# Transposes by DMA from the fourth tile on, weight copies stored over five tiles, and the first half of the values' projection moved to the front

### Which function is being tuned?

```python
h = rms_norm(x, g_pre)
u, v, z_a, q, f, inp, z_b, a_a, a_b = split(h @ w_in)          # 9 x 1024 columns
y_a = (spatial_gating(gelu(u), gelu(v)) * silu(z_a)) @ w_branch_a
forget = lb + (1 - lb) * sigmoid(f)
o = hgrn2_chunked(silu(q) / sqrt(128), 1 - forget, log(forget), inp)   # 8 heads, state of 128 x 128
y_b = (rms_norm(o, hgrn_norm_g) * silu(z_b)) @ w_branch_b
merged = sigmoid(a_a) * y_a + sigmoid(a_b) * y_b
x = x + rms_norm(merged @ w_out, g_post)
e = p @ w_ple
return x + rms_norm(e * sigmoid(x @ w_ple_gate + b_ple_gate), g_ple)
```

### What was edited?

From tile 3 on (tile 2 for x1) the turns are transposing DMA transfers of 128 x 1024 bf16 from SBUF to SBUF, issued by SyncE between its weight loads; TensorE and ScalarE leave out theirs. The tile of the keys gets a layout in which a block of 128 tokens lies together, and the head norm's weight is applied in place after the transfer. A weight block is stored as its bf16 copy in one of the first five tiles instead of the first two (3, 5, 7, 8 and 3 blocks instead of 11, 13 and 2), and is read as float32 and cast until then: 22, 23, 18, 11 and 3 casts in tiles 0 to 4 instead of 22, 15 and 2. In tile 0 the first half of the values' projection (INP) runs ahead of F and starts with the first 128 tokens; the first statistics and loads go block by block.

```diff
 
     def TB(b):
         return PB[b][:, :].bitcast(BF16)
+
+    def by_dma(g):
+        return g >= DMA_TILE
+
+    def x1_by_dma(g):
+        return DMA_TILE - 1 <= g < NT - 1
+
+    def n_dma(g):
+        return 16 * (g - DMA_TILE + 1)
+
+    def n_dma_x1(g):
+        return 16 * (g - DMA_TILE + 2)
+
+    def by_chunk(ap):
+        return ap.rearrange("p (c t) -> p c t", c=NB)
 
     def st_x(g, k):
...
     stream = []
     for g in range(NT + 1):
         new, old = g < NT, g > 0
-        if new:
+        if new and not old:
+            stream += [BLK_INP] + two(BLK_F) + [BLK_INP + 1]
+        elif new:
             stream += two(BLK_F)
         if old:
             stream += two(BLK_WO)
-        if new:
+        if new and old:
             stream += two(BLK_INP)
         if old:
             stream += two(BLK_WG)
     uses = {}
     for i, b in enumerate(stream):
         uses.setdefault(b, []).append(i)
-    stored_at = {b: u[min(b % 2, len(u) - 1)] for b, u in uses.items()}
+    store_tiles = (
+        (BLK_U, BLK_AA, BLK_WB),
+        (BLK_WO, BLK_Q, BLK_ZA, BLK_V, BLK_WA),
+        (BLK_F + 1, BLK_INP, BLK_WG, BLK_ZB, BLK_U + 1, BLK_AB, BLK_WB + 1),
+        (BLK_F, BLK_WO + 1, BLK_INP + 1, BLK_Q + 1, BLK_ZA + 1, BLK_V + 1, BLK_AA + 1, BLK_WA + 1),
+        (BLK_WG + 1, BLK_ZB + 1, BLK_AB + 1),
+    )
+    stored_at = {}
+    for g, blks in enumerate(store_tiles):
+        for b in blks:
+            u = uses[b]
+            stored_at[b] = u[min(g - (1 if b >= BLK_WO else 0), len(u) - 1)]
 
     def is_cast(i):
         return i <= stored_at[stream[i]]
...
             m.then_inc(s_full[b], 1)
 
         def tr_h(g, tb):
+            if by_dma(g):
+                return
             pe.wait_ge(s_hn, 4 * g + tb + 1)
...
                 m.then_inc(s_full[b], 1)
 
         def kv(g, c):
-            wait_evac(("KT", g, c))
+            if by_dma(g):
+                pe.wait_ge(d_KT[c], n_dma(g))
+            else:
+                wait_evac(("KT", g, c))
             wait_evac(("INP", g, c, 0))
...
             m.then_inc(s_full[b], 1)
 
         pe.wait_ge(d_a, 16 * 2)
+        tr_h(0, 0)
+        tr_h(0, 1)
+        i, w = next_block()
         for tb in range(NB):
-            tr_h(0, tb)
+            wait_evac(("hT", 0, tb))
+            token_major_half("INP", 0, hT, 0, tb, w)
+            if tb + 2 < NB:
+                tr_h(0, tb + 2)
+        wdone[i] = fill[("INP", 0, 3, 0)]
...
                 if g == 1:
                     pe.wait_ge(d_k, 16 * 2)
                 for tb in range(NB):
-                    wait_evac(("x1T", g - 1, tb))
+                    if x1_by_dma(g - 1):
+                        pe.wait_ge(d_x1T[tb], n_dma_x1(g - 1))
+                    else:
+                        wait_evac(("x1T", g - 1, tb))
                     for half, w in ((0, w0), (1, w1)):
...
                 def during_wb(n):
                     if nxt and n == 1:
                         tr_h(g + 1, 3)
-                for c in range(NB):
-                    wait_evac(("obT", g, c))
+                pe.wait_ge(s_ob, 4 * g + 4)
                 feature_major("WB", g, obT, during_wb)
 
...
             dve.wait_ge(s_evac[b], n)
 
         def h_norm(g, tb):
-            k = 4 * g + tb
-            if tb == 0:
-                dve.wait_ge(s_xr, g + 1)
-            if k >= 2:
-                b, n = fill[("hT", (k - 2) // 4, (k - 2) % 4)]
-                dve.wait_ge(s_full[b], n)
+            if g == 0:
+                dve.wait_ge(s_xr, tb + 1)
+            elif tb == 0:
+                dve.wait_ge(s_xr, g + NB)
+            if tb >= 2:
+                if by_dma(g):
+                    dve.wait_ge(d_hT[tb - 2], n_dma(g))
+                else:
+                    b, n = fill[("hT", g, tb - 2)]
+                    dve.wait_ge(s_full[b], n)
             dve.scalar_tensor_tensor(out=hx[tb % 2][:, :], in0=X[g % 2][:, tb, :], scalar=st_x(g, 2)[:, tb:tb + 1],
...
             m.then_inc(s_on, 1)
 
         def ev_o(g, c):
-            b = full(("obT", g, c))
-            dve.tensor_tensor(out=obT[:, :, c * 128:(c + 1) * 128], in0=TB(b).rearrange("p (a b) -> p a b", a=8),
-                              in1=hgF.unsqueeze(2).broadcast_to([128, 8, 128]), op=ALU.mult).then_inc(s_evac[b], 1)
+            ob = obT[:, :, c * 128:(c + 1) * 128]
+            if by_dma(g):
+                dve.wait_ge(d_oT[c], n_dma(g))
+                src = ob
+            else:
+                b = full(("obT", g, c))
+                src = TB(b).rearrange("p (a b) -> p a b", a=8)
+            m = dve.tensor_tensor(out=ob, in0=src, in1=hgF.unsqueeze(2).broadcast_to([128, 8, 128]), op=ALU.mult)
+            m.then_inc(s_ob, 1)
+            if not by_dma(g):
+                dve.wait_ge(s_ob, 4 * g + c + 1)
+                dve.sem_inc(s_evac[b], 1)
 
         def gate_product(g, p):
...
             rsqrt(st_o(c, 2), st_o(c, 1), 8).then_inc(s_or, 1)
 
         cast_load(0)
-        pool.wait_ge(d_x[0][2], 16)
         cast_load(1)
         pool.wait_ge(s_cD, 3)
-        x_rsqrt(0)
+        first_x_rsqrt(0)
+        first_x_rsqrt(1)
         cast_load(2)
+        first_x_rsqrt(2)
+        first_x_rsqrt(3)
         cast_load(3)
...
                 r = g * TT + tb * 128
                 sp.dma_start(out=y_d[r:r + 128, :], in_=X[g % 2][:, tb, :]).then_inc(d_y[tb], 16)
 
-        load_x(0)
+        def turn_h(g, tb):
+            if g < NT and by_dma(g):
+                b, n = fill[("AB", g - 1, 7)]
+                sp.wait_ge(s_full[b], n)
+                sp.wait_ge(s_hn, 4 * g + tb + 1)
+                sp.dma_start_transpose(out=hT[:, :, tb * 128:(tb + 1) * 128],
+                                       in_=hx[tb % 2][:, :]).then_inc(d_hT[tb], 16)
+
+        def turn_x1(g, tb):
+            if x1_by_dma(g):
+                sp.wait_ge(s_x1b, 4 * g + tb + 1)
+                sp.dma_start_transpose(out=x1T[:, :, tb * 128:(tb + 1) * 128],
+                                       in_=hx[tb % 2][:, :]).then_inc(d_x1T[tb], 16)
+
+        def turn_k(g, c):
+            if by_dma(g):
+                sp.wait_ge(s_KF, 4 * g + 4)
+                if c >= 2:
+                    b, n = fill[("kv", g, c - 2, 1)]
+                    sp.wait_ge(s_full[b], n)
+                sp.dma_start_transpose(out=KTr[c % 2][:, :].rearrange("p (j d) -> p j d", j=8),
+                                       in_=KF[:, c, :, :].rearrange("p j t -> p (j t)")).then_inc(d_KT[c], 16)
+
+        def turn_o(g, c):
+            if by_dma(g):
+                sp.wait_ge(s_on, 4 * g + c + 1)
+                sp.dma_start_transpose(out=obT[:, :, c * 128:(c + 1) * 128], in_=szb[:, c, :]).then_inc(d_oT[c], 16)
+
+        sp.dma_start(out=X[0][:, 0, :], in_=x_d[0:128, :]).then_inc(d_x[0][0], 16)
         sp.dma_start(out=gpre_b[:, :], in_=gpre_d).then_inc(d_a, 16)
         sp.dma_start(out=ident[:, :], in_=ident_d).then_inc(d_a, 16)
+        for tb in range(1, NB):
+            sp.dma_start(out=X[0][:, tb, :], in_=x_d[tb * 128:(tb + 1) * 128, :]).then_inc(d_x[0][tb], 16)
         for dst, src in ((X[1][:, 0, 640:656], lbl_d), (X[1][:, 0, 0:512], wsT_d), (X[1][:, 0, 512:640], triu_d),
                          (X[1][:, 1, 0:512], bs_d)):
             sp.dma_start(out=dst, in_=src).then_inc(d_s, 16)
...
             new, old, nxt = g < NT, g > 0, g + 1 < NT
             n_blk = (22 if new else 0) + (4 if old else 0)
             for k in range(n_blk):
+                if k == 1 and new:
+                    turn_h(g, 2)
+                if k == 2 and new:
+                    turn_h(g, 3)
+                if new and old:
+                    if k == 8:
+                        turn_x1(g - 1, 0)
+                        turn_x1(g - 1, 1)
+                        turn_x1(g - 1, 2)
+                    if k == 9:
+                        turn_x1(g - 1, 3)
+                    if k == 10:
+                        turn_k(g, 0)
+                        turn_k(g, 1)
+                    if k == 15:
+                        turn_k(g, 2)
+                    if k == 17:
+                        turn_k(g, 3)
+                    if k == 19:
+                        turn_o(g, 0)
+                    if k == 21:
+                        turn_o(g, 1)
+                    if k == 23:
+                        turn_o(g, 2)
+                    if k == 25:
+                        turn_o(g, 3)
                 if not is_cast(i):
                     load_w(i)
                 if i >= 2 and is_stored(i - 2):
...
                     if g == 0:
                         sp.wait_ge(s_evac[fill["wsum"][0]], fill["wsum"][1])
                     load_x(g + 1)
+            turn_h(g + 1, 0)
+            turn_h(g + 1, 1)
         for tb in range(NB):
             sp.wait_ge(d_y[tb], 16 * NT)
 

...
```

More of the change, by code:

```diff
@@ L28 @@
 BLK_WA, BLK_WB, BLK_WO, BLK_WG = 18, 20, 22, 24
+DMA_TILE = 3
 def build(nseq, T):
@@ L95, in build @@
     QF = sb("QF", [128, 8, TT], BF16)
-    KF = sb("KF", [128, 8, TT], BF16)
```

(69 more changed lines are left out.)

### Where does the old version spend its time?

How to read it: one execution, slowest core, us unless ns; L and a number is a source line. 1 busy time by engine, 2 the same in 40 slices (tenths; PEclk the granted TensorE clock), 3 DMA queues, 4 the chain that set the end, 5 groups by cost and what they waited for, 6 DMA issues and landing times.

```text
span 3312.3 us, 58465 instructions; the slowest of 8 cores (3295.5 to 3312.3 us)
## 1 busy us (share of the span) xinstructions
PE 3210.0 (97%) x18657; PEld 1589.3 (48%) x18657; DVE 1824.6 (55%) x2940; ACT 1733.6 (52%) x3597; POOL 702.3 (21%) x797
## 2 busy tenths in 40 slices
PE   6878999999999999999999999999999999999996
PEld 3434444545454454544545454454544545454453
DVE  3445455665545665555665555665555665555654
ACT  5425446365553745546465563755546465553642
POOL 0112122221221212222121222212221121222213
PEclk9989999999999999999999999999999999999998
DMA  9995876345353533545345453543536345353432
GB/s 199 196 197 148 229 202 211 131 154 181 140 182 146 186 143 140 184 144 190 140 145 182 148 182 141 179 149 136 193 137 198 136 141 186 146 189 140 169 128 77
DMA packets 86551, 541.71 MB, mean 164 GB/s; under 512 B 10096, under 2 KB 10352, under 8 KB 29680
## 3 DMA queue, kind: packets, MB, share of 16 engines
q1 hardware_dynamic: 78048, 492.10, 42.1%
q0 software_dynamic: 8208, 45.88, 8.7%
HBM read 523.00 MB, written 60.82 MB: 176 GB/s over the span
## 4 chain that ended last, share of the span: by engine, by line
PE 90%; DMA 7%; issue 1%; ACT 1%; DVE 1%; POOL 1%; SPq 0%; POOLq 0%; DVEq 0%; ACTq 0%
PE ps_PB L254 50%; PE ps_PB L264 31%; DMA s_wslot<-wblk 4%; PE ps_PB L271 3%; DMA wsc<-s_wslot 2%; PE ps_PB L393 2%; PE ps_PB L338 1%; PE ps_PB L328 1%; DMA s_wslot<-wsc 1%; PE ps_PB L330 1%; PE ps_PB L312 1%; DMA s_X<-x 1%; PE ps_PB L297 0%; PE ps_PB L299 0%; POOL s_stat L1050 0%
## 5 line engine op out<-in xcount | busy, mean ns | idle before, releaser
L254 PE MATMUL ps_PB<-s_hT,s_wslot 128*128 128x512 bf16 x6144 | 1384.5, 380 | 9.6 <-DMA s_wslot<-wblk 4.3
L254 PEld LDWEIGHTS ps_PB<-s_hT,s_wslot 128*128 128x128 bf16 x6144 | 589.5, 98 | 679.5 <-issue 21.6
L264 PE MATMUL ps_PB<-s_wslot,s_hT 128*128 128x512 bf16 x3072 | 703.4, 381 | 13.9 <-DMA s_wslot<-wblk 13.9
L264 PEld LDWEIGHTS ps_PB<-s_wslot,s_hT 128*128 128x128 bf16 x3072 | 293.3, 98 | 338.9 <-issue 19.7
L1050 POOL TENSOR_TENSOR s_stat<-s_stat,s_neghalf 128x1 f32<-128x1 f32 (+2 forms) x272 | 270.2, 994 | 44.7 <-POOL s_stat L1091 13.3
L819 DVE TENSOR_TENSOR s_Am<-ps_PB,s_trim 128x512 bf16<-128x512 f32 x128 | 82.4, 686 | 351.6 <-PE ps_PB L299 351.6
L264 PE MATMUL ps_PB<-s_wslot,s_vx 128*128 128x512 bf16 x1024 | 244.5, 382 | 8.1 <-DMA s_wslot<-wblk 8.1
L264 PE MATMUL ps_PB<-s_wslot,s_gz 128*128 128x512 bf16 x1024 | 227.8, 384 | 20.1 <-DMA s_wslot<-wblk 17.4
L610 ACT ACTIVATE s_A<-ps_PB 128x512 f32<-128x512 f32 x128 | 76.4, 597 | 299.0 <-PE ps_PB L254 299.0
L254 PE MATMUL ps_PB<-s_gz,s_wslot 128*128 128x512 bf16 x1024 | 228.7, 379 | 0.1
L254 PE MATMUL ps_PB<-s_A,s_wslot 128*128 128x512 bf16 x1024 | 226.2, 379 | 2.3 <-DMA s_wslot<-wblk 2.3
(11 more groups left out here) (103 smaller groups left out, 4215.8 us busy)
## 6 DMA issues: line engine op xcount, KB each, us to landing
s_wslot<-wsc SPq DMA_DIRECT2D x377, 1024.0 KB, 5.1
s_wslot<-wblk POOLq DMA_DIRECT2D x39, 1024.0 KB, 17.4
s_X<-x SPq DMA_DIRECT2D x64, 512.0 KB, 9.0
y<-s_X SPq DMA_DIRECT2D x64, 512.0 KB, 10.3
wsc<-s_wslot SPq DMA_DIRECT2D x26, 1024.0 KB, 13.9
s_pT<-p POOLq DMA_DIRECT2D x16, 256.0 KB, 8.5
s_gpre_b<-gpre_b SPq DMA_DIRECT2D x1, 512.0 KB, 16.3
s_gpost_b<-gpost_b SPq DMA_DIRECT2D x1, 512.0 KB, 23.2
```

The lines of the kernel that those rows point to most:

```text
L254: m = pe.matmul(PB[b][:, :], w[:, kc, cb * 128:(cb + 1) * 128], rhs[:, kc, :], start=kc == 0, stop=kc == 7)
L264: m = pe.matmul(PB[b][:, :], lhs[:, kc, tb * 128:(tb + 1) * 128], w[:, kc, :], start=kc == 0, stop=kc == 7)
```

### How long did it take before?

| what | value |
|---|---|
| time, median of 3 runs | 3315.08 us (3314.22 to 3317.94) |
| span of the profiled execution, slowest core | 3312.3 us |
| spans of the eight cores | 3295.5 to 3312.3 us |
| TensorE busy | 3210.0 us (97%) |
| VectorE, ScalarE, GpSimd busy | 1824.6, 1733.6, 702.3 us |
| chain that ended last, by engine | TensorE 90%, DMA 7% |
| loads of stored weight copies | 377, 1024 KB each, 5.1 us to landing |
| cast loads of weights | 39, 1024 KB each as written, 17.4 us to landing |
| stores of weight copies | 26, 1024 KB each, 13.9 us to landing |

### Did it help?

New time over old: 1.0217, so slower.

| what | before | after |
|---|---|---|
| time, median of 5 runs | 3317.94 us | 3384.14 us |
| ratio after to before | | 1.0217 (95% interval 1.0182 to 1.0252) |
| span of the profiled execution, slowest core | 3312.3 us (core 5) | 3404.3 us (core 0) |
| spans of the eight cores | 3295.5 to 3312.3 us | 3336.8 to 3404.3 us |

What follows compares the result with a forecast made beforehand. Past the start TensorE was taken to set the time, with DMA engines at three to five tenths. The sum was 3315 - 91 - 20 + 10 = 3214 us, with a range of 3150 to 3290 us.

Steps and rivals of the forecast that it cites:

- -91 us for the transposes: Tiles 3 to 15 (x1 2 to 14): 208 groups of eight transposes leave TensorE's path at 0.44 us each, 91 us gone.
- -20 us for the start: Start: fewer stores in the first tile, waits for casts shrink and spread, earlier first matmuls; a gain of 20 us.
- +10 us for the transposing transfers' side effects: 16 transfers of 256 KB per tile on the weights' queue: queueing and late transposes cost TensorE about 10 us in all.
- The strongest way to the other side: Transposing transfers take 8 us or more, weights come 14 us late in 13 tiles: near 3390 us; slower given 0.13.

### Why was the prediction wrong?

Main cause of the measured outcome: two losses that arise in tiles 1 to 4, of about 55 us each, against a gain of 33 us. The first is the cost of spreading the weight copies' stores over five tiles, which doubles the cast loads (77 instead of 39): with no transposing transfers at all the kernel stood at 1.0152 of the time before, against 0.9985 with the stores in two tiles as well. The second is transposing transfers that ran beside these cast loads: beginning them at tile 5, behind the last cast, gave 1.0037 instead of 1.0217, 60 us, and the longest landing of the transfers of x1 (the residual after the first sum) fell from 50.5 to 9.0 us on the slowest core. In the changed kernel no transfer took over 10.5 us unless a cast was in flight beside it.

In the prediction's own terms: -91 us for the transposes measured -33 us, -20 us for the start measured +50 us (1.0152 with the new start and the five-tile stores, no transposing transfers), and +10 us for the transposing transfers' side effects measured +55 us. The step that turned the sign is the second, with the third.

Point by point:

- *TensorE sets the time and loses 208 groups of transposes at 0.44 us, 91 us.* The work did leave TensorE, but a late tile went only from 199.2 to 196.4 us, not by 7.0 us. TensorE got a new wait of 3.2 us a tile (41.8 us in 13 waits) for a PSUM bank, because VectorE waited for an output's transposing transfer ahead of the addition that frees the bank. With those two swapped, in the kernel whose transposing transfers begin at tile 5, a late tile went from 195.9 to 193.4 us and the kernel from 1.0037 to 0.9954. The term was 91 us; with the stores in two tiles the transposing transfers brought 33 us.
- *The start gains 20 us, since stores leave its saturated DMA engines and waits only spread.* Here the prediction failed first. The first gate projection did start 19 us earlier with the five-tile stores (a mean over the eight cores of 268.6 against 288.0 us, both without transposing transfers), but the next four tiles gave back 71 us on the slowest cores. I compared the DMA time of a cast (6.8 us) with TensorE's 7 us for a block, a rate, and did not ask when each cast is issued. The slots of two blocks come free together, and GpSimd issued the casts for them 16 us later, behind its residual additions, with the DMA engines at 0.00 for the first 7 us of these. Moving that issue alone took the kernel without transposing transfers from 1.0152 to 1.0048. The reordered start by itself measured 0.9985 (0.9957 to 1.0014), nothing.
- *Transposing transfers cost at most twice a plain one, some 30 us a tile, DMA near six tenths, 10 us for TensorE.* The average was right as a sum for a tile: with stores in two tiles the hardware queue's time rose from 43.2% of 3313.7 us to 56.4% of 3281.4 us, 419 us for 208 transfers, 2.0 us of all engines each or 32 us a tile, at a DMA share of 0.64. By the same queue's plain bytes (1431 us for 492 MB) a plain 256 KB transfer is worth 0.76 us, so the factor was 2.6 and not at most 2 (which would be 24 us a tile); that the sum came near is luck in part. The failure was to price the transfers by an average: in tile 3 they ran beside casts, and one took 50.5 us, with TensorE idle for 34.6 us behind transfers of x1 and its granted clock at 0.50.
- *The strongest way to the other side was near 3390 us by transfers of 8 us in every tile.* The time was close, the mechanism was not: 2.0 us each, and later tiles became faster. The loss lay in four tiles.

The Trainium skill, in "Advanced Engine Details and Errata", section "X-Bar Transpose (TRN2)", has transposing DMAs on this chip as fast as regular ones. The runs here differ: 256 KB took 2.0 us of all engines as a transposing transfer from SBUF to SBUF and 0.76 us as plain bytes of the same queue, which run nearly all between HBM and SBUF, and the measurement decides. No run has plain transfers from SBUF to SBUF. The Trainium skill, in "DMA: Bandwidth & Descriptors", section "Rules for kernel authors", says, of transfers that corrupt each other unless they are serialized, that a transpose next to ordinary DMAs needs nothing. That is a rule on the data; the time is another matter here: x1's transfers took up to 50.5 us beside casts and stores, and at most 9.0 us when begun after the last cast (slowest core of each run; 10.4 us was then the longest of all transposing transfers on any core). The same section says that DMAs issued from SyncE, ScalarE and GpSimd all run on the same 16 engines; the trace agrees, as a cast issued beside x1's transposes took up to 41.1 us to land against a median of 14.2 us.

### What carries over to other kernels?

A sound rate is not enough for a stream of loads: look at who issues each load, what stands ahead of it in that engine's program, and when its slot comes free. Before moving work onto the DMA queues, look at what else they carry in those very stretches, and begin behind the heaviest of it (here the cast loads). When an engine must wait for such a transfer, put ahead of that wait whatever frees a resource for the bottleneck.

### What did the runs show of the hardware?

Beside a cast load from float32 a 128 x 1024 bf16 transposing transfer took up to 29.2 us to land, and up to 50.5 us where a store was in flight too, against a median of 5.8 us; beside a store alone none took over 10.5 us. In the worst stretch, from 745 to 775 us, the DMA engines were busy at a share of 1.00 and above and moved 40 to 104 GB/s. With the stores in two tiles, away from casts, such a transfer took 2.0 us of all engines for its 256 KB, against 0.76 us for plain bytes of its queue, and it left weight loads nearly alone: their median landing over the run was 5.9 us with transposing transfers and 5.5 us without, both with the stores in two tiles.
